# The rotary turn of queries and keys: a product with a constant matrix in place of row transfers

## What was changed

The pairs are swapped, with the sign, by a product with a constant 128x128 matrix `turn` on TensorE, one product for each of the 15 slices (five tiles, three column groups), in banks 2 and 3 of PSUM. These products stand in TensorE's program behind the slices of the tiles three further on, one behind each. DVE multiplies the bank by the sine, now unsigned, into `rope_t` and adds; POOL's cosine product and DVE's addition go by slice in place of by tile. The transfers of rows, the clear of `rot` and their semaphores are gone; one transfer for `turn` is added.

```diff
@@ -88,6 +88,11 @@
     mask = np.where(band, 0.0, NEG).astype(np.float32)
     mask_first = np.where(band & (k >= P), 0.0, NEG).astype(np.float32)
     half = ROPE_DIM // 2
+    turn = np.zeros((P, P), np.float32)
+    for base in (0, SWA_HD):
+        for d in range(half):
+            turn[base + d + half, base + d] = -1.0
+            turn[base + d, base + d + half] = 1.0
     inv = np.float32(ROPE_THETA) ** (-np.arange(half, dtype=np.float32) / np.float32(half))
     pos = np.concatenate([np.arange(SEQ), np.zeros(GAP), PAST + np.arange(DEC)]).astype(np.float32)
     ang = pos[None, :] * inv.astype(np.float32)[:, None]
@@ -96,9 +101,9 @@
     for base in (0, SWA_HD):
         for h in (0, half):
             cos[base + h:base + h + half] = np.cos(ang)
-            sin[base + h:base + h + half] = np.sin(ang) if h else -np.sin(ang)
+            sin[base + h:base + h + half] = np.sin(ang)
     return {"c_ident": ident, "c_cumsum": cumsum, "c_causal": causal.astype(np.int32), "c_mask": mask,
-            "c_mask_first": mask_first, "c_cos": cos, "c_sin": sin}
+            "c_mask_first": mask_first, "c_turn": turn, "c_cos": cos, "c_sin": sin}
 
 
 def align(address):
@@ -151,7 +156,7 @@
         self.er_ready, self.er1_ready, self.erec_ready = map(sem, ("er_ready", "er1_ready", "erec_ready"))
         self.silu_ready, self.o_normed, self.gla_out = map(sem, ("silu_ready", "o_normed", "gla_out"))
 
-        self.rot_cleared, self.rope_sin, self.rope_cos = map(sem, ("rot_cleared", "rope_sin", "rope_cos"))
+        self.rope_mm, self.rope_sin, self.rope_cos = map(sem, ("rope_mm", "rope_sin", "rope_cos"))
         self.rope_done, self.mem_turned, self.mem_hi_done = map(sem, ("rope_done", "mem_turned", "mem_hi_done"))
         self.mem_lo_done, self.mk_turned, self.mk_ready = map(sem, ("mem_lo_done", "mk_turned", "mk_ready"))
 
@@ -291,7 +296,8 @@
     mem_lo = m.take("mem_lo", [P, KD, MEM], F32R)
     m = Arena(nc, ROPE_AT, MEM_AT - ROPE_AT)
     mem_rows = [m.take(f"mem_rows{i}", [P, D], F32) for i in range(2)]
-    rot = [m.take(f"rot{i}", [P, TT], F32) for i in range(2)]
+    turn = m.take("turn", [P, P], F32)
+    rope_t = [m.take(f"rope_t{i}", [P, GW], F32) for i in range(2)]
     m = Arena(nc, QS_AT, 2 * TT * 4 + 64)
     cos = m.take("cos", [P, TT], F32)
     sin = m.take("sin", [P, TT], F32)
@@ -442,7 +448,6 @@
     y_stored, y_first = sem("y_stored"), sem("y_first")
     raw_b_landed, x1_back = sem("raw_b_landed"), sem("x1_back")
     h_landed = [sem(f"h_landed{i}") for i in range(2)]
-    rot_landed = [sem(f"rot_landed{i}") for i in range(2)]
 
     X_GROUP = (0, 1, 2, 3, 3, 4, 4, 5, 5)
 
@@ -460,10 +465,6 @@
     def rope_ready(c):
 
         return PS_ATT + 3 * ATT_CHUNKS.index(c) + 3
-
-    def rot_count(k):
-
-        return 64 * (k // 2 + 1)
 
     def keep_cols(t):
 
@@ -630,6 +631,7 @@
         for s in range(3):
             sp.wait_ge(gate_stored[s], 16 * 16)
         sp.wait_ge(q.st_state, 32)
+        sp.dma_start(turn[:, :], I["c_turn"]).then_inc(q.att_consts, 16)
         sp.dma_start(cos[:, :], I["c_cos"]).then_inc(q.att_consts, 16)
         sp.dma_start(sin[:, :], I["c_sin"]).then_inc(q.att_consts, 16)
         for j in range(2):
@@ -642,27 +644,9 @@
         def mem_tile(turn, slot, h, k2):
             load(turn, slot, [(flat(slot, s, 512), w_kv[:, 2 * k2 + s, 512 * h:512 * h + 512]) for s in range(2)])
 
-        def rope_rows(k):
-
-            c = ROPE_CHUNKS[k]
-            sp.wait_ge(q.proj_free, rope_ready(c))
-            if k >= 2:
-                sp.wait_ge(q.rope_done, k - 1)
-            for base in (0, SWA_HD):
-                for to, of in ((base, base + 8), (base + 8, base)):
-                    sp.dma_start(rot[k % 2][to:to + 8, :], z[of:of + 8, c, :]).then_inc(rot_landed[k % 2], 16)
-
-        sp.wait_ge(q.rot_cleared, 1)
-        rope_rows(0)
-        rope_rows(1)
         for i in range(4):
             cols(T_MQ // 2 + i, 0, w_in, C_MQ + i * P)
             mem_tile(T_MQ // 2 + i, 1, 0, i)
-            if i == 0:
-                rope_rows(2)
-                rope_rows(3)
-            if i == 1:
-                rope_rows(4)
         for i in range(4):
             mem_tile(T_MV // 2 + i // 2, i % 2, 1, i)
         last = gate_loop(T_GATE_B // 2, 16, 4, gate_st2, PS_GATE_B)
@@ -885,11 +869,12 @@
         pool.dma_start(O["s_gla"][0, 0].rearrange("h k v -> k h v"), S_a[:, :, :]).then_inc(q.st_state, 16)
 
 
-        pool.wait_ge(q.att_consts, 32)
-        for k in range(5):
-            c = ROPE_CHUNKS[k]
-            pool.wait_ge(rot_landed[k % 2], rot_count(k))
-            pool.tensor_tensor(z[:, c, :], z[:, c, :], cos[:, :], ALU.mult).then_inc(q.rope_cos, 1)
+        pool.wait_ge(q.att_consts, 48)
+        for k in range(15):
+            c = ROPE_CHUNKS[k // 3]
+            g0, w = GROUPS[k % 3]
+            pool.wait_ge(q.rope_mm, k + 1)
+            pool.tensor_tensor(z[:, c, g0:g0 + w], z[:, c, g0:g0 + w], cos[:, g0:g0 + w], ALU.mult).then_inc(q.rope_cos, 1)
 
 
         def att_stage(t, b):
@@ -907,7 +892,7 @@
                 pool.wait_ge(q.proj_free, PS_MEM)
             pool.tensor_copy(mqs[b][:, :, 0:w], z[:, 4:8, bass.ds(c, w)]).then_inc(q.staged, 1)
 
-        pool.wait_ge(q.rope_done, 5)
+        pool.wait_ge(q.rope_done, 15)
         pool.wait_ge(q.mem_turned, 2)
         att_stage(0, 0)
         att_stage(1, 1)
@@ -1186,6 +1171,13 @@
         gla_tile(NT, DEC, S_b, S_a, att_slice)
 
 
+        def rope_turn(k):
+            c, (g0, w) = ROPE_CHUNKS[k // 3], GROUPS[k % 3]
+            pe.wait_ge(q.proj_free, rope_ready(c))
+            if k >= 2:
+                pe.wait_ge(q.rope_sin, k - 1)
+            pe.matmul(bank(2 + k % 2)[:, 0:w], turn[:, :], z[:, c, g0:g0 + w], start=True, stop=True).then_inc(q.rope_mm, 1)
+
         def mem_rows_turn(t):
             pe.wait_ge(q.mem_in, 64)
             dst = pair8(4 + 2 * t)
@@ -1221,6 +1213,10 @@
             tile_start(turn_, slot)
             for gi in range(3):
                 proj_slice(PS_ATT + 3 * n_ + gi, (PS_ATT + 3 * n_ + gi) % 2, slot, gi)
+                if n_ == 3 and gi == 0:
+                    pe.wait_ge(q.att_consts, 48)
+                if 3 <= n_ < 8:
+                    rope_turn(3 * (n_ - 3) + gi)
                 if n_ == 5 and gi < 2:
                     mem_rows_turn(gi)
             if n_ >= 6:
@@ -1689,7 +1685,7 @@
                     act.activation(mem_hi[:, :, t * P:(t + 1) * P], pair8(4 + 2 * t), ACT.Copy).then_inc(q.mem_hi_done, 1)
             if 6 <= n_ < 9:
                 split_hi(T_MQ // 2 + n_ - 5, 1, used=(q.mem_used, n_ - 5))
-        act.wait_ge(q.rope_done, 3)
+        act.wait_ge(q.rope_done, 9)
         for t in range(2):
             act.wait_ge(q.proj_done, PS_MEM + t + 1)
             act.activation(mk_rows[:, t, :], bank(6 + t), ACT.Copy).then_inc(q.proj_free, 1)
@@ -1729,7 +1725,7 @@
                 act.wait_ge(q.pv_mm, t * 3 - 1)
             act.activation(vt[b][0:w, :], bank(7)[0:w, 0:P], ACT.Copy).then_inc(q.vt_ready, 1)
 
-        act.wait_ge(q.rope_done, 5)
+        act.wait_ge(q.rope_done, 15)
         exp_unit(0, 0, 0, 0, P, 2 * P)
         act.wait_ge(q.mk_turned, 1)
         act.activation(mkT[0][:, :, :].rearrange("p h (t c) -> p (h t) c", t=2), pair8(4), ACT.Copy).then_inc(q.mk_ready, 1)
@@ -2201,21 +2197,19 @@
 
 
         def rope(k):
-            c = ROPE_CHUNKS[k]
-            dve.wait_ge(rot_landed[k % 2], rot_count(k))
-            dve.tensor_tensor(rot[k % 2][:, :], rot[k % 2][:, :], sin[:, :], ALU.mult).then_inc(q.rope_sin, 1)
+            c, (g0, w) = ROPE_CHUNKS[k // 3], GROUPS[k % 3]
+            dve.wait_ge(q.rope_mm, k + 1)
+            dve.tensor_tensor(rope_t[k % 2][:, 0:w], bank(2 + k % 2)[:, 0:w], sin[:, g0:g0 + w], ALU.mult).then_inc(q.rope_sin, 1)
             dve.wait_ge(q.rope_sin, k + 1)
             dve.wait_ge(q.rope_cos, k + 1)
-            dst = z[:, c, :] if c < 8 else kpad[:, P:P + TT]
-            dve.tensor_tensor(dst, z[:, c, :], rot[k % 2][:, :], ALU.add).then_inc(q.rope_done, 1)
-
-        dve.wait_ge(q.att_consts, 32)
-        for i in range(2):
-            last = dve.memset(rot[i][:, :], 0.0)
-        last.then_inc(q.rot_cleared, 1)
+            dst = z[:, c, g0:g0 + w] if c < 8 else kpad[:, P + g0:P + g0 + w]
+            dve.tensor_tensor(dst, z[:, c, g0:g0 + w], rope_t[k % 2][:, 0:w], ALU.add).then_inc(q.rope_done, 1)
+
+        dve.wait_ge(q.att_consts, 48)
         for n_ in range(2, 10):
             if 3 <= n_ < 8:
-                rope(n_ - 3)
+                for gi in range(3):
+                    rope(3 * (n_ - 3) + gi)
             if n_ < 6:
                 split_lo((T_ATT + n_ + 2) // 2, n_ % 2)
             else:
```

## What the kernel has to compute

```python
def partial_rope(x, pos):
    half = ROPE_DIM // 2                    
    inv = ROPE_THETA ** (-jnp.arange(half, dtype=jnp.float32) / half)
    ang = pos.astype(jnp.float32)[:, None] * inv[None, :]
    cos, sin = jnp.cos(ang)[:, None, :], jnp.sin(ang)[:, None, :]
    xr = x[..., :ROPE_DIM].astype(jnp.float32)
    x1, x2 = xr[..., :half], xr[..., half:]
    rot = jnp.concatenate([x1 * cos - x2 * sin, x2 * cos + x1 * sin], axis=-1).astype(x.dtype)
    return jnp.concatenate([rot, x[..., ROPE_DIM:]], axis=-1)

# in _layer
z = x @ w["w_in"]
gq, gk, gv, gr, ga, sq, sk, sv, mq, gl = jnp.split(z, SPLIT_AT, axis=-1)
...
q = partial_rope(sq.reshape(B, T, SWA_HEADS, SWA_HD), pos)
k = partial_rope(sk.reshape(B, T, SWA_KV_HEADS, SWA_HD), pos)
```

## The kernel as it stood

| | |
|---|---|
| time, median of 3 runs | 1841.75 us (1841.34 to 1842.6) |
| profiled execution: its own time | 1841.75 us |
| profiled execution: span | 1839.9 us |
| mean granted TensorE clock | 0.997 |
| TensorE (PE) busy | 1817.0 us, 99% of the span |
| DVE, ACT, POOL busy | 979.3, 709.8, 232.0 us |
| chain that ended last | PE 94%, DVE 3%, ACT 1%, issue 1%, DMA 1% |
| transfers | 181033 packets, 180.23 MB, mean 98 GB/s; under 512 B 20540 |

### One profiled run, no edit

One profiled execution on the slowest core, in us unless ns is written; L12 is line 12 of the kernel. 1 busy time (PEld: TensorE's weight loads), 2 busy tenths in 40 slices (PEclk: granted clock), 3 DMA queues, 4 the chain that ended last, 5 costly groups with the idle time before them and its releaser, 6 DMA issues.

```text
span 1839.9 us, 31377 instructions
## 1 busy us (share of the span) xinstructions
PE 1817.0 (99%) x12054; PEld 1742.5 (95%) x12054; DVE 979.3 (53%) x1344; ACT 709.8 (39%) x1259; POOL 232.0 (13%) x324
## 2 busy tenths in 40 slices
PE   8999999999999999999999999999999999999997
PEld 8999999999999889999999889999999999999997
DVE  3111143434333465555657479777767776654464
ACT  3112323323222454446334135554445544443342
POOL 0000000000011020000000004323333231001011
PEclk9999999999999999999999999999999999999999
DMA  5111112113142221112546223222222221784762
GB/s 162 46 46 46 43 55 77 59 54 77 54 114 74 71 89 44 46 43 68 157 137 209 77 84 96 70 85 77 80 69 70 91 81 64 248 280 149 229 220 77
DMA packets 181033, 180.23 MB, mean 98 GB/s; under 512 B 20540, under 2 KB 148733, under 8 KB 180956
## 3 DMA queue, kind: packets, MB, share of 16 engines
q1 hardware_dynamic: 179100, 173.17, 30.9%
q0 software_dynamic: 1856, 5.99, 0.9%
HBM read 143.01 MB, written 35.53 MB: 97 GB/s over the span
## 4 chain that ended last, share of the span: by engine, by line
PE 94%; DVE 3%; ACT 1%; issue 1%; DMA 1%; POOL 0%; SPq 0%; ACTq 0%; POOLq 0%; DVEq 0%
PE banks L1462 23%; PE banks L1023 18%; PE banks L1024 18%; PE banks L1025 18%; PE banks L1419 5%; PE banks L1274 3%; PE banks L1243 2%; PE banks L1260 1%; PE banks L1245 1%; PE banks L1141 1%; PE banks L1145 1%; PE banks L1109 1%; PE banks L1161 0%; PE banks L1103 0%; PE banks L1430 0%
## 5 line engine op out<-in xcount | busy, mean ns | idle before, releaser
L1023 PE MATMUL banks<-act_hi,w_hi 128*128 128x352 f32 (+1 forms) x1200 | 397.4, 331 | 1.3 <-DVE act_lo L2122 1.3
L1024 PE MATMUL banks<-act_lo,w_hi 128*128 128x352 f32 (+1 forms) x1200 | 389.3, 324 | 0.0
L1025 PE MATMUL banks<-act_hi,w_lo 128*128 128x352 f32 (+1 forms) x1200 | 389.3, 324 | 0.0
L2108 DVE TENSOR_TENSOR w_lo<-w_raw,w_hi 128x1024 fp32r<-128x1024 f32 x70 | 85.8, 1226 | 376.9 <-ACT w_hi L1565 376.9
L1023 PEld LDWEIGHTS banks<-act_hi,w_hi 128*128 128x128 f32 x1200 | 226.3, 189 | 13.7 <-issue 9.3
L1462 PE MATMUL banks<-x_free_r,a_hi 128*128 128x256 f32 x1232 | 226.8, 282 | 0.8 <-DVE a_lo L2437 0.5
L1024 PEld LDWEIGHTS banks<-act_lo,w_hi 128*128 128x128 f32 x1200 | 226.4, 189 | 0.0
L1025 PEld LDWEIGHTS banks<-act_hi,w_lo 128*128 128x128 f32 x1200 | 226.3, 189 | 0.0
L1462 PEld LDWEIGHTS banks<-x_free_r,a_hi 128*128 128x128 f32 x1232 | 190.1, 188 | 1.3 <-DVE x_free_r L2463 0.7
L1462 PE MATMUL banks<-xs_hi,a_hi 128*128 128x274 f32 x616 | 178.8, 290 | 1.6 <-DVE xs_lo L2463 1.0
L1462 PE MATMUL banks<-xs_lo,a_hi 128*128 128x274 f32 x616 | 178.4, 290 | 0.0
(11 more groups left out here) (310 smaller groups left out, 3422.6 us busy)
## 6 DMA issues: line engine op xcount, KB each, us to landing
w_raw<-in_w_down SPq DMA_DIRECT2D x112, 256.0 KB, 3.4
w_raw<-in_w_in SPq DMA_DIRECT2D x100, 256.0 KB, 3.3
gate_in<-gates_scratch SPq DMA_DIRECT2D x24, 529.0 KB, 3.7
h_keep<-conv SPq DMA_DIRECT2D x22, 530.0 KB, 2.7
w_raw<-in_w_up SPq DMA_DIRECT2D x44, 256.0 KB, 3.8
x_free<-in_w_up SPq DMA_DIRECT2D x44, 256.0 KB, 3.8
h_raw<-h_keep SPq DMA_DIRECT2D x22, 384.0 KB, 5.2
gates_scratch<-gate_st SPq DMA_DIRECT2D x32, 176.0 KB, 1.9
```

Of the source, the lines that this page charges most:

```text
L1023: pe.matmul(out, hi, b_hi, start=start, stop=False)
L1024: pe.matmul(out, hi, b_lo, start=False, stop=False)
L1025: return pe.matmul(out, lo, b_hi, start=False, stop=stop)
L2108: dve.tensor_tensor(dst[:, :, :], w_raw[slot][:, :, :], src[:, :, :].bitcast(F32), ALU.subtract).then_inc(q.w_split_lo, 1)
```

## Measured

Change in run time: +0.52%.

| | before | after |
|---|---|---|
| time, median | 1841.55 us (4 runs, 1841.3 to 1842.6) | 1850.68 us (4 runs, 1849.74 to 1853.51) |
| ratio to before | | 1.0052, 95% interval 1.0038 to 1.0066 |
| span of the profiled execution | 1839.9 us | 1849.5 us |
| clear of `kpad` to first scores product | 103.80 us | 112.74 us |

The account below looks back on a forecast made before the run. TensorE was taken to bound the kernel where the change acts; 15 added products at 0.76 us (0.66 for columns, 0.1 for the return) sum to 11.4 us, giving 1853.0 us, range 1850.0 to 1856.5 us.

Parts of the forecast that it names:

- That TensorE sets the time there: From 525.6 to 537.3 and 548.9 to 576.8 us TensorE is busy in every microsecond, at a granted clock of 1.00.
- That the row transfers, off the path, give nothing back: Removing 20 small transfers, two clears and the wait for rows, which ran beside a busy TensorE, gains nothing.
- The strongest opposing case: Product start and return hide behind weight loads, and rotation transfers had slowed awaited loads: near 1838 us; chance of faster 0.02.
- The price of a product, 0.66 us for the columns and 0.1 us for the way back: Between projection products, each of 15 f32 products costs TensorE 0.76 us, 11.4 us in sum.
- That DVE's extra slices delay the weights by 0.3 us at each of two tiles: At tile ends DVE turns a last slice before making low-half weights: 0.3 us at each of two tiles, in the range's upper half.

## Afterwards

### Why the direction was right and the size too large

The main cause: TensorE was already busy in every microsecond of the stretch where the rotation is made (from DVE's clear of `kpad` to the first scores product), and the change gave it 15 f32 products of 352 or 354 columns at 0.59 us each. 15 x 0.59 = 8.85 us; the stretch grew from 103.80 to 112.74 us, by 8.94 us, and the time by 9.1 us, from 1841.55 to 1850.68 us. It was shown from both sides: the kernel before with 15 such products added, their results unread, took 1851.5 us and 8.43 us more in the stretch, and the changed kernel with the products alone left out took 1841.33 us, with the stretch back at 103.79 us.

**That TensorE sets the time there: right.** It was busy for all of the 103.80 us before and for 112.68 of the 112.74 us after, at a granted clock of 1.00, which is the 2.4 GHz level. The busy share hides small holes, though: at three tile ends of the kernel before, TensorE's load of the next weights waited 0.39 us for DVE, and two products stood 0.62 us apart there. With the unread products added, where two of these loads no longer waited, the same products stood 0.39 us apart, so a wait cost 0.23 us.

**That the row transfers, off the path, give nothing back: right.** With everything of the change but the products, so without the 20 transfers and the two clears, the ratio to the kernel before was 0.9999 (0.9989 to 1.0008). The strongest opposing case that was named had two halves. That those transfers had slowed loads that TensorE awaits is refuted by the same run. That the new product's start and the return to the projection hide behind weight loads came true, as the next step shows, but the products' columns remained to be paid.

**The price of a product, 0.66 us for the columns and 0.1 us for the way back: this step missed.** It forecast 11.4 us, where the measured price of 0.59 us gives 8.85. The forecast, 1853.0 us, was 2.3 us too high. The range held the result since it reached down to 1850.0 us, with 0.7 us to spare; no reason was given for that lower part, and two of seven runs (1849.74 and 1849.54 us) lie below it, so that it held is in part luck. The price was scaled from two f32 products of 512 columns that stood in another stage, one of which contracts only 33 rows. The weight loads at those two products in the kernel before:

```profile
482.53 0.35 PEld L1166 LDWEIGHTS banks<-sp_a,ones 128*128 128x128 f32 x2
483.64 0.13 PEld L1103 LDWEIGHTS banks<-wa,ga_s 33*32 33x32 f32 x2 [0.76 <-issue]
484.61 0.19 PEld L1023 LDWEIGHTS banks<-act_hi,w_hi 128*128 128x128 f32 x1 [0.84 <-issue]
```

The load for the full product, at 482.53, ran under the product before it, with no idle time ahead. The load for the 33-row product and the load for the product behind it came 0.76 and 0.84 us after the load before them had ended, with the product ahead all but over, so they lay open on TensorE's path. By columns, 0.59 us for 352 makes 0.86 us for 512; these two products took 0.95 and 0.97 us from start to start, some 0.1 us more each, and the first product behind was followed 0.1 us late. The prediction took these open loads for the price of f32 and of the return. (No run moved these loads; that they make the extra time is read from the trace alone.) The products of the change contract 128 rows, and none of their 30 loads was put down as waiting; the load of the next weights began at 530.55, while the product that began at 530.25 still had to run. Issued twice, a product added another 0.59 us and 8.89 us in the stretch, so no part of the price is paid once for each place.

The columns alone would have given the size. The Trainium skill, page "FP8 and Floating Point Precision", section "TensorE Precision Notes", states that a true f32 product takes four passes through the array. An estimate by that page, assuming one column a clock: 4 x 352 columns at the 2.4 GHz level are 0.587 us. The trace agrees: 0.59 us for 352 columns.

**That DVE's extra slices delay the weights by 0.3 us at each of two tiles: right as a mechanism, and smaller in effect.** TensorE's loads waited for the low half of the weights for 1.2 us in three places both before and after; measured on TensorE's starts, the two tiles came 0.10 us later and 0.05 us earlier than before. The product itself holds TensorE up and so hides these waits: with unread products they fell to 0.4 us in one place. DVE, which turns the last slice first, brings them back. The difference between the stretch with unread products and the stretch with the change is 112.74 - 112.23 = 0.51 us, the only part of the loss that the hand-over holds. One term was too small: POOL's last slice at the seventh tile took 0.96 us, where a third of its 2.06 us, 0.69 us, was counted. A run with DVE's order changed, weights first, was not tried.

### What to carry to other kernels

Where TensorE is busy without a gap, work moved onto it has to be paid in full there; in this kernel 20 small transfers beside a busy TensorE cost nothing, and 15 f32 products cost 8.9 us. Price a new product from one of the same form, rows contracted and data type, and look at whether the weight loads beside the priced product have idle time in front of them. A wait that ends just in time can hide a part of an addition, or come back with it, so look at the engine that feeds the next weights as well as at TensorE.

### What the runs showed of the hardware

Unexpected was how differently the weight loads of two kinds of f32 product stand in the records. All the loads for the 33-row product of the kernel before, in the view by line, with the idle time in front of them (total, places):

```profile
L1103 PEld LDWEIGHTS banks<-wa,ga_s x18: 102/183/186, 215.5 to 483.7; 33*128 33x128 f32 x16, 33*32 33x32 f32 x2
...
  issue: 6.3, 9
```

Each of its nine places has idle time of TensorE's weight loads in front, 0.70 us on the mean (6.3 / 9), while the view lists none in front of the 30 loads of the new 128-row products. At all nine the load behind the 33-row product also came late, 0.76 us after the load before it at eight and 0.84 us at the last. What holds these loads back, the 33 rows or something else about these products, was not tried and stays open.
